# Layer 0's deferred modulation, divided anew among three engines and two stages

### What is the reference?

```python
def adaln(cond, w, b):                      # w: 1024 x 6144
    m = (jax.nn.silu(cond) @ w + b)[..., None, :]
    return jnp.split(m, 6, axis=-1)
...
    for layer in range(DEPTH):
        mp = adaln(c_ctx, ada_w[layer], ada_b[layer])
        ms = adaln(c, ada_w[layer], ada_b[layer])
        hp, hs = modulate(yp, mp[0], mp[1]), modulate(ys, ms[0], ms[1])
        ...                                  # the mixer: in layer 0 latent attention, 16 heads
        yp = layer_norm(ALPHA * yp + mp[2] * op, ln_g[layer, 0], ln_b[layer, 0])
        ...                                  # mp[3], mp[4], mp[5]: the feed-forward part
```

### What was edited?

Two of the six groups (16 steps) go to VectorE between its instructions in the projections, through four load buffers. Four groups (32 steps) stay in the attention, five steps a pair in pairs 0 to 6: ScalarE makes the two products of a step (the second over the loaded weights themselves), GpSimd adds them to the accumulators, VectorE keeps only the closing sums. The waits and transfers of SyncE, and GpSimd's order within a pair, change with it.

```diff
-LATE_STEPS = KD * ADA_LATE // 2
-LATE_PAIR = 6
+EARLY = 2
+LATE_STEPS = KD * EARLY
+PAIR_STEPS = KD * (ADA_LATE - EARLY)
+LATE_PAIR = 7
+PER_PAIR = 5
+LATE_TOTAL = {(1, 7): 2, (3, 3): 3, (5, 0): 4, (6, 5): 5}
+PRODUCTS_AT = {0: 0, 2: 1, 4: 2, 6: 3, 7: 4}
...
+        def late_products(s):
+
+            first = m_mla[0].tab[:, 2, 0:512] if s % 2 else m_late.product[:, :]
+            return first, m_late.step[s % 2][:, :]
...
+            def early_step(s):
+
+                c, k = divmod(s, KD)
+                if s == 0:
+                    sp.wait_ge(ada_lo, ADA_FIRST)
+                if s >= 4:
+                    sp.wait_ge(unit_used, s - 3)
+                cb = c + ADA_FIRST // 2
+                sp.dma_start(m_early.step[s % 4][:, :], a["ada_w"][0][k * P:(k + 1) * P, cb * 512:(cb + 1) * 512]
+                             ).then_inc(ada_land[s % 4], 16)
+
+            def late_step(s):
 
                 c, k = divmod(s, KD)
                 if s == 0:
                     sp.wait_ge(q_mla[0].in_mm, q_mla[0].at.in_mm + C_MLA_IN)
+                    sp.wait_ge(unit_used, LATE_STEPS)
                 if s >= 2:
-                    sp.wait_ge((unit_used, late_used)[i], s - 1)
-                cb = 2 * c + i + ADA_FIRST // 2
-                sp.dma_start(m_late.step[i][s % 2][:, :], a["ada_w"][0][k * P:(k + 1) * P, cb * 512:(cb + 1) * 512]
-                             ).then_inc(ada_land[2 * i + s % 2], 16)
+                    sp.wait_ge(late_used, s - 1)
+                cb = c + EARLY + ADA_FIRST // 2
+                sp.dma_start(m_late.step[s % 2][:, :], a["ada_w"][0][k * P:(k + 1) * P, cb * 512:(cb + 1) * 512]
+                             ).then_inc(ada_land[s % 2], 16)
 
...
-                    pieces(0, [[(c, 0, CH)] for c in MLA_IN], 1)
+                    pieces(0, [[(c, 0, CH)] for c in MLA_IN], 1, 3)
+                    for s in range(4):
+                        early_step(s)
+                    pieces(0, [[(c, 0, CH)] for c in MLA_IN], 3)
                     n = HEADS_AT + HEADS_AHEAD + RAW
-                    stream(C_MLA_IN, n)
+                    stream(C_MLA_IN, HEADS_AT + 1)
+                    for i, (s0, s1) in enumerate(((4, 7), (7, 11), (11, 13), (13, LATE_STEPS))):
+                        for s in range(s0, s1):
+                            early_step(s)
+                        stream(HEADS_AT + 1 + i, HEADS_AT + 2 + i)
                     for s in range(2):
-                        late_step(s, 1)
-                        late_step(s, 0)
+                        late_step(s)
                     for j in range(LATE_PAIR):
                         stream(n + j, n + j + 1)
-                        for s in range(4 * j + 2, min(4 * j + 6, LATE_STEPS)):
-                            late_step(s, 1)
-                            late_step(s, 0)
+                        for s in range(PER_PAIR * j + 2, min(PER_PAIR * (j + 1) + 2, PAIR_STEPS)):
+                            late_step(s)
...
-                    for cd in range(2):
-                        by = sc_c[:, k, cd:cd + 1]
-                        if k == 0:
-                            last = nc.gpsimd.tensor_scalar(acc[:, cd, :], step[:, :], by, None, ALU.mult)
+                    pool.wait_ge(late_product, s + 1)
+                    if k == 0 and c >= 2:
+                        pool.wait_ge(unit_red, EARLY + c - 1)
+                    acc = m_late.acc[c % 2]
+                    for cd, product in enumerate(late_products(s)):
+                        if k:
+                            last = nc.gpsimd.tensor_tensor(acc[:, cd, :], acc[:, cd, :], product, ALU.add)
                         else:
-                            ch(nc.gpsimd.tensor_scalar(product[:, :], step[:, :], by, None, ALU.mult))
-                            last = nc.gpsimd.tensor_tensor(acc[:, cd, :], acc[:, cd, :], product[:, :], ALU.add)
-                            if cd == 0:
-                                ch(last)
+                            last = nc.gpsimd.tensor_scalar(acc[:, cd, :], product, 1.0, 0.0, ALU.mult, ALU.add)
                     last.then_inc(late_used, 1)
                     pool.wait_ge(late_used, s + 1)
 
-                late = L == 0
+                def late_steps(j, n0, n1):
+
+                    if L == 0 and j < LATE_PAIR:
+                        for s in range(PER_PAIR * j + n0, min(PER_PAIR * j + n1, PAIR_STEPS)):
+                            late_step(s)
+
                 for j in range(HEADS // 2):
-                    if late and j < LATE_PAIR:
-                        late_step(4 * j)
-                        late_step(4 * j + 1)
-                    if late and j == LATE_PAIR:
-                        pool.wait_ge(unit_red, ADA_LATE)
+                    late_steps(j, 0, 1)
                     if j:
-                        lo_part(j - 1)
+                        lo_part(j - 1, (0,))
                     stream(chunk + j, chunk + j + 1)
+                    if j:
+                        lo_part(j - 1, (1,))
                     for u in range(BLOCKS):
-                        if late and j < LATE_PAIR and u in (2, 4):
-                            late_step(4 * j + 1 + u // 2)
+                        if u in (0, 2, 4):
+                            late_steps(j, 1 + u // 2, 2 + u // 2)
                         diagonal(j, u)
+                    late_steps(j, 4, 5)
...
+                def late_step(s):
+
+                    c, k = divmod(s, KD)
+                    act.wait_ge(ada_land[s % 2], 16 * (ADA_FIRST // ADA_SLOTS + LATE_STEPS // 4 + s // 2 + 1))
+                    if s >= 2:
+                        act.wait_ge(late_used, s - 1)
+                    for cd, product in enumerate(late_products(s)):
+                        last = af(product, m_late.step[s % 2][:, :], ACT.Identity, bias=eps[:, 3:4], scale=sc_c[:, k, cd:cd + 1])
+                    last.then_inc(late_product, 1)
...
                     for u in range(8):
                         turned(j, u)
                         exponential(j, u + 2)
+                        s = PER_PAIR * j + PRODUCTS_AT.get(u, 0)
+                        if L == 0 and j < LATE_PAIR and u in PRODUCTS_AT and s < PAIR_STEPS:
+                            late_step(s)
...
+                def early_steps(s0, s1):
+
+                    for s in range(s0, s1) if L == 0 else ():
+                        c, k = divmod(s, KD)
+                        dve.wait_ge(ada_land[s % 4], 16 * (ADA_FIRST // ADA_SLOTS + s // 4 + 1))
+                        for cd in range(2):
+                            by, acc = sc_c[:, k, cd:cd + 1], m_early.acc[:, cd, :]
+                            if k:
+                                last = stt(acc, m_early.step[s % 4][:, :], by, acc, ALU.mult, ALU.add)
+                            else:
+                                last = ts(acc, m_early.step[s % 4][:, :], by, None, ALU.mult)
+                        last.then_inc(unit_used, 1)
+                        dve.wait_ge(unit_used, s + 1)
+                        if k == KD - 1:
+                            late_total(c)
+                            dve.wait_ge(unit_red, c + 1)
+
+                early_steps(0, 8)
                 dve.wait_ge(q.tab, q.at.tab + 16 * 7)
                 dve.wait_ge(q.in_mm, q.at.in_mm + 3)
                 tt(halves(m.kraw[:, :]), pair(2), halves(m.tab[:, 2, :]), ALU.mult).then_inc(q.kr, 1)
+                early_steps(8, 11)
                 dve.wait_ge(q.rsd, q.at.rsd + 1)
...
                 tt(m.klo[:, :, :], m.c32[:, :, :], m.khi[:, :, :].bitcast(F32), ALU.subtract).then_inc(q.klo, 1)
+                early_steps(11, LATE_STEPS)
                 dve.wait_ge(q.rsd, q.at.rsd + 2)
...
-                def late_step(s):
-
-                    c, k = divmod(s, KD)
-                    dve.wait_ge(ada_land[s % 2], 16 * (ADA_FIRST // ADA_SLOTS + s // 2 + 1))
-                    step, acc = m_late.step[0][s % 2], m_late.acc[0]
-                    for cd in range(2):
-                        by = sc_c[:, k, cd:cd + 1]
-                        if k:
-                            last = stt(acc[:, cd, :], step[:, :], by, acc[:, cd, :], ALU.mult, ALU.add)
-                        else:
-                            last = ts(acc[:, cd, :], step[:, :], by, None, ALU.mult)
-                    last.then_inc(unit_used, 1)
-                    dve.wait_ge(unit_used, s + 1)
-
-                def late_total(c):
-
-                    if c % 2:
-                        dve.wait_ge(late_used, KD * (c // 2 + 1))
-                    flat = m_late.acc[c % 2].rearrange("p d n -> p (d n)").rearrange("p (b x) -> p b x", x=32)
-                    nc.vector.tensor_reduce(m.part[:, 32 * c:32 * c + 32], flat, AX.X, ALU.add, apply_transpose=True).then_inc(unit_red, 1)
 
                 def reciprocals(j, qt):
                     dve.wait_ge(q.pexp, q.at.pexp + BLOCKS * j + 2 * qt + 2)
@@ -2640,12 +2695,8 @@
                         maximum(j, u + 2)
```

(43 more changed lines are left out.)

### Where does the old version spend its time?

One profiled execution on the slowest core, in us unless ns is written; L12 is line 12 of the kernel. 1 busy time (PEld: TensorE's weight loads), 2 busy tenths in 40 slices (PEclk: granted clock), 3 DMA queues, 4 the chain that ended last, 5 costly groups with the idle time before them and its releaser, 6 DMA issues.

```text
span 3712.6 us, 72727 instructions
## 1 busy us (share of the span) xinstructions
PE 3410.7 (92%) x30948; PEld 3213.7 (87%) x30948; DVE 2282.0 (61%) x3263; ACT 927.6 (25%) x1893; POOL 1911.4 (51%) x1510
## 2 busy tenths in 40 slices
PE   7888999999789788889999994999999999999998
PEld 6666899999789678888999993899998777999997
DVE  4667778787872667646774869774766555611115
ACT  4323230001353345542300013300013333310010
POOL 4686446565355556525565651465654223455552
PEclk9999999999899889999999997999999999999999
DMA  5211134443245443322343430343432000222221
GB/s 200 74 63 52 54 123 160 144 142 112 77 171 177 128 103 93 84 84 90 120 136 120 144 99 32 115 152 120 131 110 75 14 18 26 67 74 74 74 74 52
DMA packets 227434, 367.57 MB, mean 99 GB/s; under 512 B 105328, under 2 KB 111664, under 8 KB 226992
## 3 DMA queue, kind: packets, MB, share of 16 engines
q1 hardware_dynamic: 169872, 250.82, 22.6%
q10 hardware_dynamic: 57248, 112.18, 8.8%
HBM read 326.41 MB, written 36.54 MB: 98 GB/s over the span
## 4 chain that ended last, share of the span: by engine, by line
PE 78%; DVE 13%; ACT 3%; issue 2%; DMA 1%; SPq 1%; ACTq 0%; POOL 0%; DVEq 0%; POOLq 0%
PE ps L934 60%; PE ps L1198 3%; PE ps L984 2%; PE ps L1229 2%; PE ps L1211 2%; PE ps L1170 1%; DVE x L2453 1%; DVE x L2462 1%; PE ps L1152 1%; DVE m_mx L2592 1%; DVE late_acc L2611 1%; DVE ps L2844 1%; DVE m_PT L2601 1%; DVE s_T L2843 1%; PE ps L1329 1%
## 5 line engine op out<-in xcount | busy, mean ns | idle before, releaser
L731 POOL TENSOR_SCALAR w_hi<-w_raw 128x1024 fp32r<-128x1024 f32 x354 | 401.3, 1134 | 1210.4 <-PE ps L934 922.1
L934 PE MATMUL ps<-f_hlo,w_hi 128*128 128x320 f32 x2688 | 612.7, 309 | 0.0
L934 PE MATMUL ps<-f_hhi,w_lo 128*128 128x320 f32 x2688 | 612.4, 309 | 0.0
L934 PE MATMUL ps<-f_hhi,w_hi 128*128 128x320 f32 x2688 | 612.2, 309 | 0.0
L2350 DVE SCALAR_TENSOR_TENSOR f_acc<-f_unit,silu_c,f_acc 128x512 f32<-128x512 f32 x532 | 601.0, 1170 | 8.2
L736 POOL TENSOR_TENSOR w_lo<-w_raw,w_hi 128x512 fp32r<-128x512 f32 x354 | 555.9, 1570 | 0.0
L734 POOL TENSOR_TENSOR w_lo<-w_raw,w_hi 128x512 fp32r<-128x512 f32 x354 | 501.6, 1417 | 29.5
L934 PEld LDWEIGHTS ps<-f_hhi,w_hi 128*128 128x128 f32 x2688 | 449.6, 188 | 0.0
L934 PEld LDWEIGHTS ps<-f_hlo,w_hi 128*128 128x128 f32 x2688 | 449.3, 188 | 0.0
L934 PEld LDWEIGHTS ps<-f_hhi,w_lo 128*128 128x128 f32 x2688 | 449.1, 188 | 0.0
L1757 ACT ACTIVATE f_sil<-ps 128x640 f32<-128x640 f32 x88 | 62.1, 705 | 1264.9 <-PE ps L934 1264.8
(11 more groups left out here) (410 smaller groups left out, 6550.8 us busy)
## 6 DMA issues: line engine op xcount, KB each, us to landing
w_raw<-in_w SPq DMA_DIRECT2D x340, 512.0 KB, 3.6
f_unit<-in_ada_w ACTq DMA_DIRECT2D x76, 1024.0 KB, 5.9
up_scratch<-r_o ACTq DMA_DIRECT2D x40, 320.0 KB, 2.5
late_step<-in_ada_w SPq DMA_DIRECT2D x48, 256.0 KB, 3.5
ada_ring<-in_ada_w SPq DMA_DIRECT2D x8, 1024.0 KB, 6.8
s_LW<-up_scratch SPq DMA_DIRECT2D x16, 320.0 KB, 4.9
s_LA<-up_scratch SPq DMA_DIRECT2D x8, 640.0 KB, 7.2
x<-in_x SPq DMA_DIRECT2D x1, 2560.0 KB, 13.3
```

Of the source, the lines that this page charges most:

```text
L731: nc.gpsimd.tensor_scalar(whi[:, slot, :], raw[:, raw_slot, :], 1.0, 0.0, ALU.mult, ALU.add).then_inc(w_hi_done, 1)
L934: last = mm(ps[:, 2 * b + h, 0:HT], w, r[:, h * HT:(h + 1) * HT], start=kt == 0 and n < 2, stop=kt == KT - 1 and n >= 4)
```

### How long did it take before?

| what | before |
|---|---|
| median of 3 runs | 3712.08 us |
| profiled execution, its own time | 3714.42 us |
| its span | 3712.6 us |
| TensorE busy | 3410.7 us (92%) |
| VectorE, ScalarE, GpSimd busy | 2282.0 (61%), 927.6 (25%), 1911.4 us (51%) |
| chain of work that ended last | TensorE 78%, VectorE 13%, ScalarE 3% |
| the multiply-adds of the deferred modulation on that chain | VectorE `late_acc`, 1% of the span |
| a late step's transfer, 256 KB | 3.5 us from issue to landing (median) |
| GpSimd's split of a chunk, three instructions' means | 1134 + 1417 + 1570 ns |

### Faster or slower?

The edit hardly moved the run time (+0.36%).

| | before | after |
|---|---|---|
| median, 9 runs each | 3712.08 us | 3725.05 us (3719.27 to 3731.33) |
| ratio, 95% interval | | 1.0036 [1.0026, 1.0047] |
| span of the profiled execution | 3712.6 us | 3723.1 us |
| VectorE, ScalarE, GpSimd busy | 2282.0, 927.6, 1911.4 us | 2264.7, 971.0, 1847.0 us |

The change costs about 13 us. VectorE and GpSimd have less to do than before, and TensorE's busy time is nearly the same (3410.7 and 3411.5 us): over the whole launch the time went into waits. The windows of the kernel after give it by stage: the projections, then the second, fourth and seventh pair, and the eighth, which has no deferred steps (start:end in us, length, then busy us and instructions by engine, the granted TensorE clock as a share of full speed, the share of the transfer engines, GB/s).

A forecast was written before the change was run, and what follows sets the result against it. It took TensorE to bound the projections and VectorE's multiply-adds to hold up the attention, about 30 us at most to win. It summed +6 us in the projections and about -1 in the attention to 3717 us, range 3698 to 3732.

The forecast's parts named there:

- What bounds the attention: Attention pairs: VectorE's multiply-adds, 1052 ns each, two a step, stand between block maxima; six pairs lose about 30 us.
- The price of ScalarE's products: Attention: some 0.6 us a product; one ahead of the copy of the turned block holds TensorE back 0.4 to 0.9 us.
- The main cause in the attention: Attention pairs: GpSimd's first step delays its chunk split, so third-step weights come 13 us after the first product, wanted after 10.
- The attention's sum: Whole attention: a pair gives back nearly all it gained, -5 to +3 us, entered in the sum as about -1.
- 2 to 3 us of stall a pair: Attention pairs with deferred steps: stall expected from the third step's late weights, 2 to 3 us each.
- The projections: Layer 0's projections: +6 us; rope product ends near 81 instead of 70, costing TensorE 3 us, the barrier some 3 more.
- the barrier behind the last split: End of projections: the queries' last split ends near 120 instead of 109.68, and the barrier costs some 3 us more.
- The way to the other side: Attention: weights land in time, a pair loses only 2.5 us, attention wins 18, kernel ends at 3700 us; faster 0.18.
- The forecast's 2.1 us for a step: Projections on VectorE: 16 steps of 2.1 us and two sums of 1.2 make 36 us.

### Why was the prediction right in direction and in its main mechanism, and short in size?

It forecast 3717 us and a range of 3698 to 3732, with half of the chance on a time within 0.3% of the one before and 0.32 on a slower one; the kernel took 3725.05, slower by 0.36%. Step by step:

- **What bounds the attention.** It said that VectorE's multiply-adds cost six pairs about 30 us, the most to be won. A pair without deferred work took 32.53 us and the sixth, with it, 36.65 before: that makes 25 us for six, not 30, and the second to the sixth took 25.8 us more together than five times 32.53. With the changed kernel's stall taken out, pairs took 34.0 to 34.3, and the first seven 17.1 us less than before. The room was there, somewhat smaller than said.
- **The price of ScalarE's products.** It took 0.6 us for one, from a plain copy of the same shape; they took 0.80 us, 0.70 from start to start. TensorE was held back 0.61 to 1.21 us instead of 0.4 to 0.9. The Trainium skill, page "ScalarE: Activation LUTs", section "What ACT_TABLE_LOAD costs", gives 186 ns + 0.833 ns an element + 93 ns for each operand that is a vector over the partitions; with two of them and 512 elements that is an estimate of 799 ns by that page, and the trace agrees, with a median of 802.
- **The main cause in the attention.** It said that the third step's weights come about 13 us after the first product, and ScalarE wants them after 10, because GpSimd splits the next weight chunk only after a step that waits for ScalarE, and SyncE issues in order. In the fourth pair the first product started at 248.57 us, ScalarE was free for the third step at 259.83 and the weights let it go at 262.06: 11.3 and 13.5 us. With the split alone moved ahead of the first step, the first seven pairs took 238.05 us instead of 258.91, and the kernel took 3703.24 us and was 0.21% faster than the one before instead of 0.36% slower. That is the main cause of the measured outcome: over 20 us lost to the order of one split.
- **The attention's sum.** The forecast was -5 to +3 us, the first seven pairs lost 3.7 and the eighth 1.5. The step that failed is the size: the products were a third dearer, and the slower matmuls behind a stall were left out. The forecast had 2 to 3 us of stall a pair; moving the split took 3.9 us off the fourth pair, 2.3 of them waits and 1.5 slower matmuls. The eighth pair, which has no deferred step, began at a lowered clock: its key products took 3.65 us for the same work that takes 2.09 to 2.11 in undisturbed pairs. That is not the late loads, as it took 34.11 us with the split moved too; ahead of it TensorE had paused for 0.97 us behind VectorE's last closing sum and the copy after it. Before the change the seventh pair carried this, behind multiply-adds and a closing sum at the end of the sixth.
- **The projections.** It forecast +6 us from a rope product that ends near 81 (it ended at 81.06) and a last split of the queries near 120 (119.69). They lost 9.1. TensorE's pause at the rope product was 3.84 us, near the 3 forecast; the other 3 us were put at the barrier behind the last split, where nothing was lost (0.71 us before and after). In their place stand 1.64 us at the value products, whose banks ScalarE empties only after it has split the queries, and 3.6 us more of busy time on TensorE, 2.8 of it slower matmuls right behind the first pause, where the granted clock of the windows was 0.75, then 0.90. That is the other step that failed: 3 us put at a place where nothing was lost, and nothing for the clock. The steps and sums cost VectorE 32 us where 36 were forecast. With the twelve later loads left out and all VectorE work kept, the projections took 61.69 us and the kernel 3715.01, so the late loads caused 7.7 of the 9.1 us, and the arithmetic at most some 1.4.
- **The way to the other side.** It said that with weights in time the kernel would end at 3700 us; with the split moved it took 3703.24. The attention of that kernel won 17.1 us in its first seven pairs, close to the 18 that the forecast gave. The 18 does not follow from its own 30 us less 2.5 for each of seven pairs, which is 12.5, so that closeness is in part luck. The forecast had the right condition for a faster kernel, and judged rightly that the change did not meet it.

### What carries over to other kernels?

A queue that issues transfers in order couples whatever stands in it: before a load is put behind another, ask what the one in front waits for, here a split on GpSimd that waited for a product on ScalarE. When work is moved to an idle engine, give the buffers that feed other stages back first, and then take the new work; one line in another order was worth some 21 us here. And price a pause of TensorE by the pause and the slower matmuls that can follow: in the projections 3.84 us of pause came with 2.8 us more of matmul time, while the pauses of 0.6 to 1.2 us in the pairs with the split moved left the granted clock at 1.00.

### What did the runs show of the hardware that was not expected?

VectorE's multiply-add of 128x512 took 752 ns as the median in the projections (737 at least, 1794 at most), and 1052 in the attention before; the slow ones of the projections stand beside GpSimd's two-operand subtractions, which in their turn took 1.75 us instead of 1.30 (from 71.32, while VectorE ran; from 63.75, while it was idle). Of the 28 in the projections, the 18 beside none of these took 0.74 to 0.75 us, and nine of the other ten 1.42 to 1.79. So in these records each of the two slowed the other when both worked at once. The forecast's 2.1 us for a step was therefore high for the projections, where a step alone takes 1.5 and the sixteen took 1.9 on average; with the loads late, that gained nothing.
